# Matmul terms taken high half first, and a new order of ScalarE and VectorE work around the first expert

## The diff under test

Three things change. In the expert passes TensorE waits for a piece's high half alone, runs the two terms with the high weights for all blocks of the piece, and then waits for the low half and runs the third term; which half of the 1024 columns comes first alternates faster (`down_last` keeps its order). In every pass VectorE's last gated product, `gated(3)`, stands ahead of the low half of piece 36 instead of behind it. Ahead of and in the first pass ScalarE makes the high half of piece 2 before it copies the gathered tokens, and those of pieces 3 to 5 before the exponential of the gates; VectorE makes the low halves of pieces 2 and 3 before the difference that feeds this exponential and that of piece 4 right behind it, `gated(0)` comes after piece 6 in every pass and the gate weights follow it, and the count of passes is computed later, behind piece 17.

```diff
--- before.py
+++ after.py
@@ -772,13 +772,13 @@
             square_sum(3, 1)
             hi_upto(P_MOE + 1)
             root(3)
+            hi_upto(P_MOE + 2)
             for j, b in enumerate((M0, M1)):
                 act.wait_ge(gat_ps, 2 * j + 2)
                 copy(xt_hi[:, 4 * j:4 * j + 4, 0:P], ps[:, b, :].rearrange("p (c t) -> p c t", c=4)).then_inc(gat_hi, 1)
-            hi_upto(P_MOE + 2)
+            hi_upto(P_MOE + 5)
             act.wait_ge(gexp_in, 1)
             nc.scalar.activation(rt_b[8][:, :, 1:2], rt_b[8][:, :, 0:1], ACT.Exp).then_inc(gexp_ok, 1)
-            hi_upto(P_MOE + HR - 1)
             nc.scalar.activation(warm[:, 2:3], nt[:, 0:1], ACT.Silu)
 
             def full_row(b):
@@ -787,7 +787,7 @@
 
             def expert(p, final=False):
                 def hi(j):
-                    if isinstance(p, int) and j < HR:
+                    if isinstance(p, int) and j < 6:
                         return
                     n = P_MOE + j
                     act.wait_ge(landed[land_slot(n)], p * (16 * LANDINGS) + 16 * landings(n))
@@ -1326,14 +1326,15 @@
                 V.tensor_tensor(xt_lo[:, 4 * j:4 * j + 4, 0:P], ps[:, b, :].rearrange("p (c t) -> p c t", c=4),
                                 xt_hi[:, 4 * j:4 * j + 4, 0:P].bitcast(F32), ALU.subtract).then_inc(gat_lo, 1)
             inverse_root(3)
+            lo_upto(P_MOE + HR - 1)
+            dve.wait_ge(sroot_ps, 1)
+            V.tensor_copy(slot_root, ps[:, D0 + 1, 0:1]).then_inc(sroot_ok, 1)
             link(V.tensor_tensor(oh2, sel, oh1, ALU.subtract))
             link(V.tensor_tensor(delta, oh2, oh1, ALU.subtract))
             link(V.tensor_tensor(delta, delta, lg, ALU.mult))
             link(V.tensor_reduce(diff, delta, axis=AX_X, op=ALU.add))
             V.tensor_tensor(diff, diff, rstd.unsqueeze(2), ALU.mult).then_inc(gexp_in, 1)
-            lo_upto(P_MOE + HR - 1)
-            dve.wait_ge(sroot_ps, 1)
-            V.tensor_copy(slot_root, ps[:, D0 + 1, 0:1]).then_inc(sroot_ok, 1)
+            lo_upto(P_MOE + HR)
             dve.wait_ge(hcol_lo, 1)
 
             def gate_weights():
@@ -1345,6 +1346,8 @@
                 link(V.tensor_tensor(oh2, oh2, bc(g2), ALU.mult))
                 link(V.tensor_tensor(comb, oh1, oh2, ALU.add))
                 link(V.tensor_copy(combs[:, :, 0:E], comb))
+
+            def pass_count():
                 link(V.tensor_tensor_scan(ranks, rt_b[9][:, 0, :], counts, 0.0, ALU.mult, ALU.add))
                 V.tensor_scalar(last_pass.bitcast(I32), ranks[0:1, E - 1:E], float(E - 1), None, ALU.add).then_inc(last_ok, 1)
                 link(V.tensor_scalar(passes.bitcast(I32), ranks[0:1, E - 1:E], float(E), None, ALU.add))
@@ -1371,7 +1374,7 @@
                 first = isinstance(p, int)
 
                 def lo(j):
-                    if first and j < HR:
+                    if first and j < HR + 1:
                         return
                     n = P_MOE + j
                     dve.wait_ge(hi_ready, p * PASS + (n + 1))
@@ -1412,12 +1415,11 @@
                     dve.wait_ge(slot_link, 3 * count)
                     V.tensor_copy(fetch_rows, slot_next[:, 0:1]).then_inc(slot_ok, 1)
 
-                lo_run(0, 3)
+                lo_run(0, 6)
+                gated(0)
                 if first:
                     gate_weights()
                     V.tensor_copy(member[:, :, 1:2], combs[:, :, 0:1]).then_inc(member_ok, 1)
-                lo_run(4, 6)
-                gated(0)
                 lo_run(7, 8)
                 if first:
                     slots_in(D0, p + 1)
@@ -1445,6 +1447,8 @@
                     V.tensor_copy(onehotT, ps[:, TB, 0:S]).then_inc(oht_ok, 1)
                 else:
                     slots_in(TB, p + 2)
+                if first:
+                    pass_count()
                 lo_run(18, 19)
                 if first:
                     further_pass(0)
@@ -1460,9 +1464,9 @@
                     further_pass(2)
                 lo_run(33, 33)
                 eT_split_lo(2)
-                lo_run(34, 36)
+                lo_run(34, 35)
                 gated(3)
-                lo_run(37, 38)
+                lo_run(36, 38)
                 eT_split_lo(3)
                 lo_run(39, 40)
                 if not final:
@@ -1908,10 +1912,13 @@
             def expert(p, final=False):
                 first = isinstance(p, int)
 
-                def slot(j):
-                    n = P_MOE + j
-                    pe.wait_ge(lo_ready, p * PASS + (n + 1))
-                    return w_hi[:, half_slot(n), :], w_lo[:, half_slot(n), :]
+                def high(j):
+                    pe.wait_ge(hi_ready, p * PASS + (P_MOE + j + 1))
+                    return w_hi[:, half_slot(P_MOE + j), :]
+
+                def low(j):
+                    pe.wait_ge(lo_ready, p * PASS + (P_MOE + j + 1))
+                    return w_lo[:, half_slot(P_MOE + j), :]
 
                 def columns(stage, i, bank, gathered=False):
                     n, m = COUNT[i], WIDTHS[i] // 512
@@ -1920,28 +1927,41 @@
                         if gathered:
                             pe.wait_ge(gat_hi, p * 2 + (q + 1))
                             pe.wait_ge(gat_lo, p * 2 + (q + 1))
-                        wh, wl = (w.rearrange("p (c n) -> p c n", c=k) for w in slot(PLACE[stage, i] + q))
+                        j = PLACE[stage, i] + q
+                        wh = high(j).rearrange("p (c n) -> p c n", c=k)
+                        for c in range(k):
+                            for xt in (xt_hi, xt_lo):
+                                for half in range(m):
+                                    T.matmul(ps[:, bank + half, :], xt[:, k * q + c, 0:P], wh[:, c, 512 * half:512 * half + 512],
+                                             start=(q, c) == (0, 0) and xt is xt_hi, stop=False)
+                        wl = low(j).rearrange("p (c n) -> p c n", c=k)
                         for c in range(k):
                             for half in range(m):
-                                o = slice(512 * half, 512 * half + 512)
-                                ins = mm3(ps[:, bank + half, :], xt_hi[:, k * q + c, 0:P], xt_lo[:, k * q + c, 0:P],
-                                          wh[:, c, o], wl[:, c, o], (q, c) == (0, 0), (q, c) == (n - 1, k - 1))
+                                ins = T.matmul(ps[:, bank + half, :], xt_hi[:, k * q + c, 0:P],
+                                               wl[:, c, 512 * half:512 * half + 512], start=False,
+                                               stop=(q, c) == (n - 1, k - 1))
                         ins.then_inc(piece_used, 1)
 
                 def down_e(i, a, b):
                     for q in range(a, b):
-                        wh, wl = (w.rearrange("p (s n) -> p s n", s=2) for w in slot(PLACE["down", i] + q))
+                        j = PLACE["down", i] + q
+                        wh = high(j).rearrange("p (s n) -> p s n", s=2)
+                        for m in range(2):
+                            for eT in (eT_hi, eT_lo):
+                                for half in range(2):
+                                    T.matmul(ps[:, D0 + half, :], eT[i % 2][:, 2 * q + m, :], wh[:, m, 512 * half:512 * half + 512],
+                                             start=(i, q, m) == (0, 0, 0) and eT is eT_hi, stop=False)
+                        wl = low(j).rearrange("p (s n) -> p s n", s=2)
                         for m in range(2):
                             for half in range(2):
-                                o = slice(512 * half, 512 * half + 512)
-                                ins = mm3(ps[:, D0 + half, :], eT_hi[i % 2][:, 2 * q + m, :], eT_lo[i % 2][:, 2 * q + m, :],
-                                          wh[:, m, o], wl[:, m, o], (i, q, m) == (0, 0, 0),
-                                          (i, q, m) == (EC - 1, COUNT[i] - 1, 1))
+                                ins = T.matmul(ps[:, D0 + half, :], eT_hi[i % 2][:, 2 * q + m, :],
+                                               wl[:, m, 512 * half:512 * half + 512], start=False,
+                                               stop=(i, q, m) == (EC - 1, COUNT[i] - 1, 1))
                         ins.then_inc(piece_used, 1)
 
                 def down_last(q, half):
                     n = PLACE["down", EC - 1] + q
-                    wh, wl = (w.rearrange("p (s n) -> p s n", s=2) for w in slot(n))
+                    wh, wl = (w.rearrange("p (s n) -> p s n", s=2) for w in (high(PLACE["down", EC - 1] + q), low(PLACE["down", EC - 1] + q)))
                     o = slice(512 * half, 512 * half + 512)
                     last = q == COUNT[EC - 1] - 1
                     for m in range(2):
```

## The computation

```python
def moe_swiglu(h, router, wg, wu, wd):
    B, S, D = h.shape                       # 1, 256, 1024
    t = h.reshape(B * S, D)
    logits = (t @ router).astype(jnp.float32)
    top_v, top_i = lax.top_k(logits, TOP_K)           # 2 of 8 experts
    gates = jax.nn.softmax(top_v, axis=-1)
    comb = jnp.sum(jax.nn.one_hot(top_i, N_EXPERTS, dtype=jnp.float32) * gates[..., None], axis=1)
    out = jnp.zeros_like(t)
    for e in range(N_EXPERTS):
        out = out + comb[:, e:e + 1].astype(t.dtype) * swiglu(t, wg[e], wu[e], wd[e])   # inner width 3584
    return out.reshape(B, S, D)
```

## Baseline

| what | before |
|---|---|
| time, median of 3 (lowest to highest) | 1384.66 us (1384.65 to 1385.15) |
| time of the profiled execution | 1384.54 us |
| its span in the profile | 1382.7 us |
| TensorE matmul (PE) busy | 1369.6 us, 99% |
| TensorE weight load (PEld) busy | 1155.8 us, 84% |
| VectorE (DVE) busy | 1119.4 us, 81% |
| ScalarE (ACT) busy | 932.3 us, 67% |
| mean granted TensorE clock | 0.998 |
| share of PE in the chain that ended last | 97% |

### Its profile

How to read it: one execution, slowest core, us unless ns; L and a number is a source line. 1 busy time by engine, 2 the same in 40 slices (tenths; PEclk the granted TensorE clock), 3 DMA queues, 4 the chain that set the end, 5 groups by cost and what they waited for, 6 DMA issues and landing times.

```text
span 1382.7 us, 18276 instructions
## 1 busy us (share of the span) xinstructions
PE 1369.6 (99%) x6801; PEld 1155.8 (84%) x6801; DVE 1119.4 (81%) x951; ACT 932.3 (67%) x737; POOL 69.4 (5%) x79
## 2 busy tenths in 40 slices
PE   9999999999999999999999999999999999999997
PEld 8988888899987888888888888888888888888885
DVE  6776554459978999898888989889898898988886
ACT  6756344345848777777777777767777686777765
POOL 4000000001220000000000000000000000000000
PEclk9999999999999999999999999999999999999999
DMA  9544655752569999999999999999999999999992
GB/s 309 186 137 169 215 191 194 234 163 92 184 262 333 410 390 362 394 406 349 388 388 367 368 385 411 341 394 389 362 374 389 409 337 385 400 354 379 387 365 103
DMA packets 147266, 437.39 MB, mean 316 GB/s; under 512 B 7241, under 2 KB 30402, under 8 KB 147218
## 3 DMA queue, kind: packets, MB, share of 16 engines
q1 hardware_dynamic: 143264, 424.44, 81.8%
q0 software_dynamic: 3600, 11.76, 2.9%
q10 hardware_dynamic: 354, 0.54, 0.1%
HBM read 428.83 MB, written 7.88 MB: 316 GB/s over the span
## 4 chain that ended last, share of the span: by engine, by line
PE 97%; DVE 1%; ACT 1%; issue 0%; DMA 0%; DVEq 0%; SPq 0%; ACTq 0%
PE ps L1514 91%; PE ps L1956 2%; PE ps L1805 1%; PE ps L2023 0%; ACT w_hi L509 0%; PE ps L1600 0%; PE ps L1730 0%; DMA xres<-in_x_dram 0%; PE ps L1882 0%; PE ps L1838 0%; PE ps L1570 0%; PE ps L1898 0%; PE ps L1609 0%; DVE w_lo L907 0%; DVE w_lo L1378 0%
## 5 line engine op out<-in xcount | busy, mean ns | idle before, releaser
L509 ACT ACTIVATE w_hi<-w_ring 128x2048 fp32r<-128x2048 f32 (+1 forms) x258 | 487.5, 1902 | 159.8 <-PE ps L1514 151.4
L1378 DVE TENSOR_TENSOR w_lo<-w_ring,w_hi 128x2048 fp32r<-128x2048 f32 x191 | 434.0, 2289 | 59.4 <-ACT w_hi L509 58.9
L1514 PE MATMUL ps<-w_hi,xt_hi 128*128 128x512 f32 (+1 forms) x1152 | 449.9, 390 | 0.9 <-DVE w_lo L1378 0.9
L1514 PE MATMUL ps<-w_lo,xt_hi 128*128 128x512 f32 (+1 forms) x1152 | 445.5, 387 | 0.0
L1514 PE MATMUL ps<-w_hi,xt_lo 128*128 128x512 f32 (+1 forms) x1152 | 445.1, 386 | 0.0
L509 ACT ACTIVATE w_hi<-work 128x2048 fp32r<-128x2048 f32 x144 | 275.3, 1918 | 123.8 <-PE ps L1514 119.0
L1514 PE MATMUL ps<-w_hi,split 128*128 128x512 f32 x1152 | 356.0, 390 | 0.0
L1378 DVE TENSOR_TENSOR w_lo<-work,w_hi 128x2048 fp32r<-128x2048 f32 x141 | 321.3, 2290 | 42.1 <-ACT w_hi L509 41.6
L1514 PEld LDWEIGHTS ps<-w_hi,xt_hi 128*128 128x128 f32 x1152 | 216.5, 188 | 44.3 <-ACT work L814 1.3
L1514 PEld LDWEIGHTS ps<-w_lo,xt_hi 128*128 128x128 f32 x1152 | 216.4, 188 | 44.3
L1514 PEld LDWEIGHTS ps<-w_hi,split 128*128 128x128 f32 x1152 | 215.2, 188 | 44.3 <-DVE w_lo L1378 0.2
(11 more groups left out here) (280 smaller groups left out, 689.7 us busy)
## 6 DMA issues: line engine op xcount, KB each, us to landing
w_ring<-in_moe_w_up_dram SPq DMA_DIRECT2D x72, 1024.0 KB, 8.5
w_ring<-in_moe_w_down_dram SPq DMA_DIRECT2D x72, 1024.0 KB, 6.9
work<-in_moe_w_gate_dram SPq DMA_DIRECT2D x64, 1024.0 KB, 7.7
w_ring<-in_moe_w_gate_dram SPq DMA_DIRECT2D x48, 1024.0 KB, 7.4
work<-in_moe_w_up_dram SPq DMA_DIRECT2D x40, 1024.0 KB, 8.1
work<-in_moe_w_down_dram SPq DMA_DIRECT2D x40, 1024.0 KB, 6.9
w_ring<-in_attn_w_qkv_dram SPq DMA_DIRECT2D x11, 1024.0 KB, 11.1
w_ring<-in_ffn_w_gate_dram SPq DMA_DIRECT2D x11, 1024.0 KB, 5.2
```

The lines of the kernel that those rows point to most:

```text
L509: return nc.scalar.activation(out, in_, ACT.Copy)
L1378: V.tensor_tensor(w_lo[:, half_slot(n), :], land(n), w_hi[:, half_slot(n), :].bitcast(F32), ALU.subtract).then_inc(lo_ready, 1)
L1514: ins = T.matmul(acc, stationary, moving, start=start and k == 0, stop=stop and k == 2)
```

## On the chip

Run time stayed within half a per cent, down by 0.29%.

The changed kernel takes 1380.82 us (median of 9 runs, 1380.77 to 1380.96), the kernel before 1384.66 us in the same comparison: 3.84 us less, a ratio of 0.9971 with a 95% interval of 0.9962 to 0.998. The span of the profiled execution falls from 1382.7 to 1379.0 us, with the granted clock at 0.998 in both.

The account below looks back on a forecast made before the run. The prediction took TensorE to bound the expert passes, so only waits could be won: 0.85 us in the first pass plus 1.5 us at the last gated product, 2.35 us (0.17%), giving 1382.3 us, range 1381.1 to 1384.1 us.

Parts of the forecast that it names:

- Bound by TensorE, no change in the matmuls' pace: Expert passes: one matmul starts every 0.227 us, reordering columns or terms leaves this, so only waits can be won.
- the added waits within a piece: Slower case: each of 336 new waits breaks the matmul stream, 0.08 us each, about 1409 us; slower by over 0.2%: 0.10.
- The last gated product: Ahead of the last chunk's transposes: they start 0.42 us after the last matmul, not 0.23; 0.19 us per pass, 1.5 us.
- The first pass: TensorE's wait for the low half of piece 4: 1.07 us lost start to start, about 0.2 kept, 0.85 us won.
- the high-half-first order by itself brings nothing more: TensorE's order within a piece in the expert passes: by itself no gain beyond the two terms.
- 0.2 us of wait for SiLU of the first chunk: First pass, piece 4: SiLU stands behind two high halves and the exponential, so about 0.2 us of wait stays.
- low halves are otherwise there in time: Expert passes: the whole trace shows a single TensorE wait for a low half, 0.9 us; other low halves are on time.

## Looking back

### Why the prediction was right in direction and too small

**The main cause.** TensorE is the limit of the expert passes, and nearly all of the 3.84 us (1384.66 to 1380.82) are waits of TensorE for VectorE that went away. The largest part is the last chunk's gated product: moved ahead of the low half of piece 36, by itself, it takes the kernel from 1384.55 to 1382.19 us, 2.36 us. The new order in the first pass gives 0.79 us alone, and the two together 3.16 us; taking each piece high half first adds the last 0.68 us. Of the parts run alone, the 0.79 us of this order and the 1.14 us of the high half first lie within the noise of their times; for these two the traces show where the gain comes from.

**Bound by TensorE, no change in the matmuls' pace: right.** The prediction said that matmuls start 0.227 us apart and that a new order of the columns and terms would not alter that. The same clean stretch shows 0.2267 us before and after. Nor did the added waits within a piece break the stream, which was named as the way to a slower kernel: the prediction counted 336, the trace has 332, as the last four pieces keep their order, and behind each of them the low half's first matmul starts 0.226 to 0.229 us after the high half's last.

**The last gated product, predicted 1.5 us, measured 2.36 us: the term was mis-sized.** The prediction took one pass, saw the transposes 0.42 us behind the last matmul instead of 0.23, and multiplied 0.19 us by eight. That part holds: by the trace the starts ahead of the transposes give 1.56 us over the eight passes. Three things were left out. In the first pass this loss was 0.31 us instead of 0.19. Behind each wait the stream is slower for a moment: eight transposes took 0.93 us after a wait and 0.87 without, 0.06 us more per pass. And VectorE, which stood idle for 0.42 us waiting for the high half of piece 36 with the gated product queued behind it, was late for the low half of piece 39 in the last pass, where TensorE's weight loads stood 0.42 us apart instead of 0.23; that cost about 0.1 us. (In the trace of the kernel with this part alone 0.13 us of the lead lies ahead of the first pass, where the code is the same.)

**The first pass, predicted 0.85 us, measured about 1.5: the step that failed is that the high-half-first order by itself brings nothing more.** The two traces show 1.18 us gained around piece 4 and 0.26 us at piece 10, 1.44 us in all. The prediction kept 0.2 us of wait for SiLU of the first chunk. With the matmul order changed alone that is what stayed, 0.23 us over two distances, since SiLU ended at 427.23 us; with the new order on ScalarE as well SiLU ends at 427.08, and the matmul at 427.24 starts in step. It also said that low halves are otherwise there in time, because the list of TensorE's waits held a single one; the low half of piece 10 was late as well. In the other seven passes the order brought nothing, as predicted. With the gate weights moved and the old matmul order the first pass loses at two places: 0.43 us between two matmuls at piece 7, since the gate weights then stand ahead of another low half, and 0.35 us at piece 10, about as before (0.33). Taking the high half first covers both, 8 matmuls or 1.8 us of room for VectorE. Alone it covers most of the wait at piece 4 as well and is worth 1.14 us, so the first pass's two remedies overlap: 0.79 and 1.14 us apart, but about 1.5 us together (3.84 less 2.36).

**Why waits were missed.** A matmul's record lasts 0.39 us while the next one starts 0.227 us after it, so the first 0.16 us of any wait lie under a record and are counted as busy. The Trainium skill says why in Perfetto Trace Analysis, section Tensor Engine Instruction (MATMUL, LD_WEIGHTS): the end of a matmul in a profile is computed from its size and not observed. The trace agrees, with 0.33 us between starts at piece 10 and no idle time noted. The weight loads of the same trace do show these waits: 0.37 us of idle time ahead of the one at piece 10, 0.23 us at piece 39 of the last pass, 0.45 to 0.57 us at the last chunk's transposes of each pass.

**What stays open.** Both the kernel with the high half first alone and that with the new first pass alone lose about 0.2 us of their lead between the third and the seventh pass; the kernel with the gated product moved alone also loses 0.05 us in the third and 0.05 us in the fifth, and the cause was not looked for. No experiment tried why the stream starts slower behind a wait. Nor was the kernel without the first pass's new order run: if the other two parts add up (2.36 and 1.14 us), that order adds only some 0.3 us to them.

### What to carry to other kernels

On an engine that is busy 99% of the time, read the distances between starts, and not the busy share or the list of waits: waits shorter than the overlap of two records do not show in the matmuls' rows. The list of the weight loads' waits is a quick way to find them. Price a wait by its length and by the slower distances behind it, and look at the first and the last pass of a loop apart from the others. Where two engines each make half of an operand, use first what comes first: it gives room at every place where small work of the slower engine may land. Moving that small work pays where the engine stood idle ahead of it (the last gated product, 2.36 us), but it can bring a wait to the piece behind it (the gate weights, 0.31 us of the about 1.2 that the wait had cost).

### What the runs showed of the hardware that was not expected

Behind a wait the second matmul comes late too: 0.31 us after the first at piece 4 before the change, 0.33 and 0.34 us at the pieces 7 and 10 of the kernels without the high-half-first order, against 0.227 us in the stream. At piece 10 the two distances together are 0.21 us over the usual, twice the 0.10 us of the first alone. The rows of the weight loads go with this: in the stream a load starts 0.23 us ahead of its matmul, while at piece 10 load and matmul both start at 445.83, the next load follows at 445.94 and its matmul at 446.17. The same late second matmul stands behind the four small slot matmuls of the first pass (421.72 to 422.04 us, 0.32), where no wait is listed, so it goes with a break in the stream and not with a wait alone.

Two matmuls in a row with the same stationary operand start no closer to each other than two with different ones: the pairs of the new order take 0.227 us per matmul like all others, and each still has its own weight load, recorded at 0.19 us. The Trainium skill, in TensorE: Matmul & The Clock Gate, section Back-to-back issue gap, has 131 ns as the sustained distance for 512 columns; here, with float32 data, 0.2267 us were measured, and the measurement decides.
